# Running sums of a gated scan taken from each chunk's middle, with the bound on the exponentials moved to the products

### What is the reference?

```python
def gla_chunk_scan(q, k, v, g, s0):
    # S_t = diag(exp(g_t)) S_{t-1} + k_t^T v_t, o_t = S_t^T q_t; CHUNK = 32
    ...
    def step(S, inp):
        qc, kc, vc, gc = inp
        cum = jnp.cumsum(gc, axis=2)
        diff = cum[:, :, :, None, :] - cum[:, :, None, :, :]
        decay = jnp.exp(jnp.where(lower, diff, -jnp.inf))
        scores = jnp.einsum('bhtk,bhtsk,bhsk->bhts', qc, decay, kc)
        o = (jnp.einsum('bhts,bhsv->bhtv', scores, vc)
             + jnp.einsum('bhtk,bhkv->bhtv', qc * jnp.exp(cum), S))
        last = cum[:, :, -1:, :]
        S = (jnp.exp(last[:, :, 0, :])[..., None] * S
             + jnp.einsum('bhsk,bhsv->bhkv', kc * jnp.exp(last - cum), vc))
        return S, o
    ...
# per direction: f = lb + (1 - lb) * sigmoid(fz), k = 1 - f, g = log(f); 4 heads, key and value width 128
```

### Which lines change?

The middle of each chunk is no longer read from the finished running sums. Before the running sum, VectorE adds up the first half of each chunk (`mids`) and subtracts that from the chunk's first entry, so that the running sum comes out relative to the middle, straight in `ex`. The small sums per chunk (`lm`, `ends`, `X`) are formed from `mids` and the last column of `ex`. The clamp on `ex` is gone; instead queries and keys are made with the minimum of the exponential and exp(80). ScalarE makes `km`, which is f - 1, by a copy with a bias, because the product for the keys now takes its scalar slot for the bound.

```diff
-        g, cum, ex = sb("s_g", [P, W]), sb("s_cum", [P, W]), sb("s_ex", [P, W])
+        g, km, ex = sb("s_g", [P, W]), sb("s_km", [P, W]), sb("s_ex", [P, W])
...
-        ends = one("s_ends", [P, 2, HEADS, CPT])
+        ends, mids = one("s_ends", [P, 2, HEADS, CPT]), one("s_mids", [P, 2, HEADS, CPT])
...
-        MID, LAST = (15, 16), (31, 0)
+        MOST = math.exp(80.0)
+        FIRST, LAST = (0, 31), (31, 0)
...
                         act.wait_ge(qk_ready[r], s + 2)
+                        nc.scalar.activation(km[r][:], f_in[r][:, u], ACT.Copy, bias=-1.0)
                         nc.scalar.activation(e1[r][:], ex[r][:], ACT.Exp)
...
                 def sums(j, u):
                     s = j * 2 + u
                     for r in range(2):
                         dve.wait_ge(g_ready[r], s + 1)
-                        nc.vector.tensor_tensor_scan(rev(r, cum[r]), rev(r, reset[r]), rev(r, g[r]), 0.0, ALU.mult, ALU.add)
+                        c = chunks(g[r])
+                        half = c[:, :, :, 0:16] if r == 0 else c[:, :, ::-1, 16:32]
+                        nc.vector.tensor_reduce(mids[:, r], half, AX.X, ALU.add)
+                    dve.drain()
+                    for r in range(2):
+                        nc.vector.tensor_tensor(at(g[r], FIRST[r], r), at(g[r], FIRST[r], r), mids[:, r], ALU.subtract)
+                    dve.drain()
+                    for r in range(2):
+                        dve.wait_ge(e_ready[r], s + 1)
+                        nc.vector.tensor_tensor_scan(rev(r, ex[r]), rev(r, reset[r]), rev(r, g[r]), 0.0, ALU.mult, ALU.add
+                                                     ).then_inc(cum_ready[r], 1)
                     dve.drain()
 
                 def exponents(j, u):
                     s = j * 2 + u
-                    for r in range(2):
-                        dve.wait_ge(e_ready[r], s + 1)
-                        mid = cum[r][:].rearrange("p (n c) -> p n c", c=CHUNK)[:, :, MID[r]]
-                        nc.vector.tensor_tensor(per_chunk(ex[r][:]), per_chunk(cum[r][:]), wide(mid), ALU.subtract)
 
                     if not isinstance(s, int) or s:
                         dve.wait_ge(fac_ready, s)
                     for r in range(2):
-                        nc.vector.tensor_tensor(lm[:, r], at(cum[r], LAST[r], r), at(cum[r], MID[r], r), ALU.subtract)
-                        nc.vector.tensor_copy(ends[:, r], at(cum[r], LAST[r], r))
-                    dve.drain()
-                    for r in range(2):
-
-                        nc.vector.tensor_scalar(ex[r][:], ex[r][:], 80.0, -80.0, ALU.min, ALU.max).then_inc(cum_ready[r], 1)
+                        nc.vector.tensor_copy(lm[:, r], at(ex[r], LAST[r], r))
+                    dve.drain()
+                    nc.vector.tensor_tensor(ends[:], mids[:], lm[:], ALU.add)
                     X = cross(sx)
+                    for r in range(2):
+                        nc.vector.tensor_tensor(X[:, r, :, 0:7:3], mids[:, r, :, 1:CPT], lm[:, r, :, 0:3], ALU.add)
+                    dve.drain()
                     nc.vector.tensor_tensor_scan(sx[:, IN:IN + 32], head0[:], ends[:].rearrange("p r h c -> p (r h c)"), 0.0, ALU.mult, ALU.add)
-                    for r in range(2):
-                        nc.vector.tensor_tensor(X[:, r, :, 0:7:3], at(cum[r], MID[r], r, 1, CPT), lm[:, r, :, 0:3], ALU.add)
                     dve.drain()
...
-                        nc.vector.tensor_tensor(qt[r][:], q_in[r][:, u], e1[r][:], ALU.mult)
-                        nc.vector.scalar_tensor_tensor(kt[r][:], f_in[r][:, u], 1.0, e2[r][:], ALU.subtract, ALU.mult
-                                                       ).then_inc(qk_ready[r], 1)
+                        nc.vector.scalar_tensor_tensor(qt[r][:], e1[r][:], MOST, q_in[r][:, u], ALU.min, ALU.mult)
+                        nc.vector.scalar_tensor_tensor(kt[r][:], e2[r][:], MOST, km[r][:], ALU.min, ALU.mult).then_inc(qk_ready[r], 1)
```

More of the change, by code:

```diff
@@ L23 @@
+import math
 from contextlib import ExitStack
@@ L482, in stage_scan @@
         o_all = keep["o_all"]
-        MID, LAST = (15, 16), (31, 0)
+        MOST = math.exp(80.0)
+        FIRST, LAST = (0, 31), (31, 0)
         place = lambda r, c: c if r == 0 else CPT - 1 - c
         chunks = lambda t: t[:].rearrange("p (h c i) -> p h c i", h=HEADS, i=CHUNK)
-        per_chunk = lambda t: t.rearrange("p (n c) -> p n c", c=CHUNK)
-        wide = lambda t: t.unsqueeze(2).to_broadcast([P, 16, CHUNK])
         def at(t, pos, r, c0=0, c1=CPT):
@@ L668, in exponents @@
                     for r in range(2):
-                        nc.vector.tensor_tensor(lm[:, r], at(cum[r], LAST[r], r), at(cum[r], MID[r], r), ALU.subtract)
-                        nc.vector.tensor_copy(ends[:, r], at(cum[r], LAST[r], r))
+                        nc.vector.tensor_copy(lm[:, r], at(ex[r], LAST[r], r))
                     dve.drain()
+                    nc.vector.tensor_tensor(ends[:], mids[:], lm[:], ALU.add)
+                    X = cross(sx)
                     for r in range(2):
-                        nc.vector.tensor_scalar(ex[r][:], ex[r][:], 80.0, -80.0, ALU.min, ALU.max).then_inc(cum_ready[r], 1)
-                    X = cross(sx)
+                        nc.vector.tensor_tensor(X[:, r, :, 0:7:3], mids[:, r, :, 1:CPT], lm[:, r, :, 0:3], ALU.add)
+                    dve.drain()
                     nc.vector.tensor_tensor_scan(sx[:, IN:IN + 32], head0[:], ends[:].rearrange("p r h c -> p (r h c)"), 0.0, ALU.mult, ALU.add)
-                    for r in range(2):
-                        nc.vector.tensor_tensor(X[:, r, :, 0:7:3], at(cum[r], MID[r], r, 1, CPT), lm[:, r, :, 0:3], ALU.add)
                     dve.drain()
```

### Where does the old version spend its time?

One profiled execution on the slowest core, in us unless ns is written; L12 is line 12 of the kernel. 1 busy time (PEld: TensorE's weight loads), 2 busy tenths in 40 slices (PEclk: granted clock), 3 DMA queues, 4 the chain that ended last, 5 costly groups with the idle time before them and its releaser, 6 DMA issues. The chain is left out here.

```text
span 5153.0 us, 99915 instructions
## 1 busy us (share of the span) xinstructions
PE 4546.2 (88%) x39035; PEld 2869.7 (56%) x39036; DVE 2510.1 (49%) x3121; ACT 1919.8 (37%) x2216; POOL 1079.2 (21%) x1071
## 2 busy tenths in 40 slices
PE   4999999966646899869999999999999999999992
PEld 3454545446645666445665566656655555656561
DVE  4010000059866555545544554666456646544555
ACT  5121222135421211224433444555455535434542
POOL 1000000036610000002222222323222222222223
PEclk6999999988856999779999999999999999999996
DMA  4112211133255443245544554767467746544646
GB/s 156 66 72 74 76 69 75 62 96 90 74 171 188 146 139 124 91 181 180 184 135 131 187 181 133 246 223 235 133 201 239 244 152 203 165 133 132 202 134 242
DMA packets 261570, 768.48 MB, mean 149 GB/s; under 512 B 40080, under 2 KB 125392, under 8 KB 207088
## 3 DMA queue, kind: packets, MB, share of 16 engines
q1 hardware_dynamic: 209680, 599.83, 32.9%
q0 software_dynamic: 49088, 156.00, 12.1%
q10 hardware_dynamic: 2592, 9.44, 0.4%
HBM read 628.06 MB, written 137.13 MB: 148 GB/s over the span
## 5 line engine op out<-in xcount | busy, mean ns | idle before, releaser
L2010 PE MATMUL e_pg<-e_w1a_h,e_xT 128*64 128x512 f16 x5088 | 813.6, 391 | 115.9 <-issue 69.2
L2010 PE MATMUL e_po<-e_w2h,e_aT 128*64 128x512 f16 x5088 | 787.7, 380 | 8.9 <-ACT e_aT L1881 8.9
L2010 PE MATMUL e_pg<-e_w1b_h,e_xT 128*64 128x512 f16 x5088 | 786.4, 379 | 4.7 <-DVE e_w1b_l L1940 4.7
L1841 POOL DMA_INDIRECT ffn<-e_out,e_dcur x159 | 323.3, 2033 | 1239.3 <-ACT e_out L1892 1050.5
L2010 PEld LDWEIGHTS e_pg<-e_w1a_h,e_xT 128*64 128x64 f16 x5088 | 344.6, 113 | 351.7 <-issue 155.9
L423 PE MATMUL p_acc<-hT_hi,p_wh 128*128 128x512 f16 (+1 forms) x1440 | 516.3, 359 | 13.7 <-DVE p_wl L386 13.7
L2010 PE MATMUL e_pg<-e_w1a_l,e_xT 128*64 128x512 f16 x2544 | 526.4, 389 | 2.1 <-issue 2.1
L424 PE MATMUL p_acc<-hT_lo,p_wh 128*128 128x512 f16 (+1 forms) x1440 | 516.2, 358 | 0.0
L425 PE MATMUL p_acc<-hT_hi,p_wl 128*128 128x512 f16 (+1 forms) x1440 | 516.1, 358 | 0.0
L2010 PE MATMUL e_pg<-e_w1b_l,e_xT 128*64 128x512 f16 x2544 | 512.8, 379 | 0.0
L2010 PE MATMUL e_po<-e_w2l,e_aT 128*64 128x512 f16 x2544 | 512.2, 380 | 0.0
(11 more groups left out here) (309 smaller groups left out, 7395.0 us busy)
## 6 DMA issues: line engine op xcount, KB each, us to landing
e_raw<-w_gate_up SPq DMA_DIRECT2D x256, 1024.0 KB, 7.4
e_raw<-w_down SPq DMA_DIRECT2D x128, 1024.0 KB, 8.5
proj<-p_ob POOLq DMA_DIRECT2D x36, 1152.0 KB, 4.6
p_raw<-w_in SPq DMA_DIRECT2D x36, 512.0 KB, 4.2
g_sg<-proj SPq DMA_DIRECT2D x9, 2048.0 KB, 11.7
o_w<-w_ada SPq DMA_DIRECT2D x8, 2048.0 KB, 8.6
e_bias<-b_gate_up SPq DMA_DIRECT2D x64, 256.0 KB, 8.8
n_x<-x SPq DMA_DIRECT2D x18, 512.0 KB, 13.8
```

Of the source, the lines that this page charges most:

```text
L1841: pool.indirect_dma_start(ffn_rows, bass.IndirectOffsetOnAxis(ap=dcur[:], axis=0), out[:], None, compute_op=ALU.add).then_inc(out_done, 16)
L2010: mm = nc.tensor.matmul(to[HALF[h]], stationary(q), w(h), start=on, stop=off)
```

### What were the times without the change?

| | before |
|---|---|
| median of three runs | 5162.1 us (5151.58 to 5163.4) |
| profiled execution, its own time | 5154.72 us |
| its span in the profile | 5153.0 us |
| mean granted TensorE clock | 0.922 |
| busy TensorE / VectorE / ScalarE / GpSimd | 4546.2 / 2510.1 / 1919.8 / 1079.2 us |
| scan stage, first and last start of a running sum | 1089.9 and 1376.8 us |

### Faster or slower?

Run time went down by 0.58%.

| | before | after |
|---|---|---|
| median | 5153.65 us (5 runs, 5151.58 to 5163.4) | 5126.16 us (5 runs, 5124.69 to 5129.19) |
| ratio, 95% interval | | 0.9942 [0.9927, 0.9956] |
| span of the profiled execution | 5153.0 us | 5124.2 us |
| scan stage, first logarithm to last copy of an output (starts) | 1089.2 to 1407.7, 318.5 us | 1088.9 to 1376.9, 288.0 us |
| one step of the scan | 17.19 us | 15.40 us |

The kernel is faster by 0.58%, 27.5 us between the medians. In the profiles the spans differ by 28.8 us and the scan stages by 30.5, so all of it comes from the scan.

What follows compares the result with a forecast made beforehand. The prediction took VectorE to bound the scan, at 17.2 us a step. Losing 5.25 us and gaining 2.5 nets 2.75 less, times eighteen steps 49 us: 5113 us, range 5092 to 5132.

Steps and rivals of the forecast that it cites:

- VectorE sets the pace before and after: Scan stage: VectorE busy 93.32 of 96 us; the new step of about 14.4 us stays above TensorE's and GpSimd's 12.
- What goes: VectorE, per scan step: middle subtractions 2.56 us, clamps 1.68, two small subtractions for `lm` 2 x 0.505; 5.25 us less.
- What comes: VectorE, per scan step: half-tile sums 0.84 us, two small subtractions and an addition 1.5, two drains 0.16; 2.5 us more.
- What stays keeps its time: VectorE's scan step: no growth counted for remaining instructions; 162 ns copies stay, bounds in the products replace one pass by one.
- New waits in the chain through scores, mask and products: TensorE's and GpSimd's chain in the scan has little slack; a third of the gain turning into waits gives 5130 us.
- the 2.75 us: Net VectorE saving per scan step, 5.25 us lost less 2.5 gained; over eighteen steps 49 us.
- GpSimd may run a little faster with less VectorE work beside it: GpSimd in the scan stage: may speed up a little as VectorE does less; no size given.

### Why was the prediction right in direction and range and too high in the gain?

The main cause of the result: VectorE is busy all through the scan, and the change took own work off it and time in which GpSimd held it up, but less than the rows of the removed instructions show, because instructions that stayed were then held up by GpSimd. One step of the scan went from 17.19 to 15.40 us, 1.79 us, and the scan stage became 30.5 us shorter; the kernel went from 5153.65 to 5126.16 us, 0.9942 [0.9927, 0.9956]. With GpSimd's products cut to an eighth the same change was worth 0.9 to 1.1 us a step, so the rest of the 1.79 has to do with GpSimd.

The forecast was 5113 us, 49 us less than a kernel before of 5162.1 us, with a range of 5092 to 5132. The measured time lies in the range, but the gain is 27.5 us, little more than half of 49 and under the 30 that the range allowed at its upper end. That the time lies inside is in part luck: over five runs the kernel before is 8.5 us faster than over the three that the forecast started from, and a gain of 27.5 us from there would have ended at 5134.6, outside.

- VectorE sets the pace before and after: right, with a limit. In 96 us of the scan it was busy 93.3 us before and 91.5 after, and without ScalarE's two new copies, 1.2 us a step, the kernel took 5124.74 us and the step stayed at 15.40. But it doesn't set the pace alone. GpSimd's products of a step run back to back beside it for 11.88 us before and 10.45 after, and 1.43 of the 1.79 us is this stretch becoming shorter.
- What goes, the two subtractions of the middle, the two clamps and the two small subtractions, put at 5.25 us a step: nearly right. Counted from start to start, 4.93 us went; 5.24 with the copies beside them, which the forecast left as they were.
- What comes, 2.5 us: too high by about 1 us. The two sums over half of each tile were put at 0.84 us and took 0.81, but two small subtractions and an addition were priced at 0.505 us each, the mean of the old small subtractions. They took 0.38 and 0.16 us in all, their drains included. That mean was itself mostly waiting: where GpSimd was idle, an old small subtraction took 0.17 us.
- What stays keeps its time: this was taken for granted, and it is the step of the sum that failed. Running sums, the sums per chunk and the small operations on the exponents of the factors took 1.66 us more per step. An addition on 8 columns went from 0.17 to 1.06 us with the same operands, and ended within 0.02 us of a GpSimd product. With GpSimd's products cut to an eighth it took 0.17 us in the kernel after, and the running sums 1.22 instead of 1.83. This miss and the one on what comes pull opposite ways; that they partly cancelled is luck.
- New waits in the chain through scores, mask and products, which were named as the place where gain may be lost: not there. A third of the 2.75 us was lost, as the forecast allowed, but inside the durations of VectorE's own instructions, so no list of waits shows it.
- GpSimd may run a little faster with less VectorE work beside it: it did, but less work is only part of the reason. Its products for `kh` fell from 5.03 to 3.06 us a pair. With only the clamp taken away they stayed at 5.03, and all products of a step took 11.51 us instead of 11.88. Where the sums over halves were put in front of the old running sums, with nothing taken away, the pair fell to 3.95. So what stands beside them counts as well.

How the two halves of the change work can be told apart. Waiting is here the mean of an instruction less its shortest time, added up over a step; it was 5.23 us before and 4.12 after. With only the bound moved, the kernel took 5142.2 us, against 5158.07 for the kernel before measured beside it: the clamp had filled 1.60 us, 0.74 came back, and the waiting stayed at 5.2 us, moved on to the small additions. With only the new running sums the time was 5134.33 us against the same 5158.07, and the waiting fell by 1.1 us. The sums over half chunks have a share in that by where they stand: put ahead of the old running sums, with nothing removed and their result unused, they cost 0.15 us a step for 0.81 of work, as the waiting fell to 4.57 us. Why the rest of that waiting went (from 4.57 to about 4.15) wasn't tried. For the whole change, own work and waiting add up to 2.3 us less a step, where 1.79 was measured; what took the other 0.5 us is open.

VectorE instructions with two inputs from SBUF were held up by GpSimd in these traces (running sums, 1.83 us against 1.20 at their shortest), and a sum with one input was not: 0.41 us, between 0.40 and 0.42, beside a running product for `kh`. The Trainium skill says the same in "SBUF — State Buffer", section "Who interferes with whom": "A DVE instruction with two SBUF inputs contends with a GpSimd instruction that reads SBUF", and it counts `tensor_reduce` on this chip among those that never contend. Against the plain count of inputs, the clamp, with one, was held up all the same, 0.84 us against 0.42 at its shortest and 0.46 with GpSimd's products cut. The same section of the Trainium skill names `tensor_scalar` among the operations that can take the port pair shared with GpSimd, and by that rule, too, the trace agrees. Not every instruction with two inputs was held up: the products for queries and keys of the second direction kept their 0.68 us, and the GpSimd products for `kh` that they overlapped took 1.56 us on average in the kernel after, against 1.04 at their shortest. So the holding up goes both ways.

### What carries over to other kernels?

- Where VectorE and GpSimd work side by side, price a VectorE instruction by its shortest time beside an idle GpSimd, not by its mean: the difference was waiting here, and waiting may move on to another instruction instead of going away.
- A tiny instruction that takes a microsecond and ends with a GpSimd instruction is the sign of it. The list of waits doesn't show this; the timelines of the two engines side by side do.
- What stands beside GpSimd's work counts as well as how much of it: a sum that GpSimd didn't hold up, placed where GpSimd had something to get done, was almost free here (0.15 us for 0.81).

### What was not expected of the hardware?

A clamp with one input, 128 x 512 in 32 bits, took 0.42 us at its shortest and 0.84 us beside GpSimd. The waiting adds up to 5.2 of 17.2 us a step in the kernel before, and cutting GpSimd's products to an eighth shortened the step by 4.8 us (17.19 to 12.36), though the list of VectorE's waits between 1120 and 1315 us names no wait for GpSimd. An addition of 0.81 us to the work of the busiest engine left the time within 0.9993 to 1.0013 of what it was.
